# Hybrid decoder step on one core: a new order of the attention stage, with the prompt's bias added by VectorE

### What is the reference?

```python
h_n = rmsnorm(h, g_pre);  z = h_n @ w_in           # q k v gate_a | indexer q k w | HGRN q f i gate | merges
# A: indexer scores choose at most 256 keys of each query (bias 0 or -BIG), 8 heads of 64
s = einsum('bthd,btkhd->bthk', q, k_sel) * HEAD_DIM ** -0.5
p = softmax(where(valid, s, -inf));  att = einsum('bthk,btkhd->bthd', p, v_sel)
# B: HGRN2, chunked: S = exp(last) * S + kd^T v;  o = q*exp(cum) @ S + causal(q k decay) @ v
mixed = sigmoid(ma) * ((att * silu(ga)) @ w_a) + sigmoid(mb) * ((rmsnorm(o) * silu(hg)) @ w_b)
h = h + rmsnorm(mixed @ w_out, g_post);  h = h + sigmoid(h @ w_pg) * (p_i @ w_pp)
```

### What does the change do?

1. The prompt's bias products (and the bf16 identity) go. VectorE has a new step `R` for each head step: it adds scores (PSUM) and `mb_p` into `Pp`, signals `att_biased`, and takes the negated maximum from there. The scale 1/8 goes into the copy of q. ScalarE's exp works in place in `Pp`. The next Q waits for `att_biased` instead of `att_exp`.
2. The order: `A` of pair m - 2 stands in round m (it was m - 1), the two R are early in a round and the two N at its end. The samples' S and V stand one chunk later, behind the P of the next chunk, and the sample's exp is split into two halves.
3. The ring: banks 4 to 6 in rounds with i of 4 or more, and banks 1 and 3 besides in the others; each step waits for the last step in its own bank.
4. SP loads two key pages ahead of the K stores and six ahead of the V stores; the decay rows are loaded once the last samples' scores and the last Q that reads the same columns are done.
5. The nine value tiles are turned one at a time between the groups of levels 0 and 1.

```diff
@@ -85,7 +85,6 @@
-        identb = take(64).bitcast(bf16)
@@ -217,8 +216,8 @@
-        smx, (snm, srs, sri) = xf(8), [xf(1) for _ in range(3)]
-        n_near = (Z - Y - 3 * SEQ - 2 * SEQ - 2 * HP * 512 - PTC * 512 - SK - P - 27) // AW
+        smx, srs, (snm, sri) = xf(8), xf(2), [xf(1) for _ in range(2)]
+        n_near = (Z - Y - 3 * SEQ - 2 * SEQ - 2 * HP * 512 - PTC * 512 - SK - P - 28) // AW
@@ -513,11 +512,15 @@
-                    smp_plan += [("K", b, g) for g in range(4 * c, min(4 * c + 4, NPG))]
-                if b >= 1 and c == 0 and b >= 2:
+                    for g in range(4 * c, min(4 * c + 4, NPG)):
+                        smp_plan += [("K", b, g)] + ([("X", b - 1, 1)] if b >= 1 and g == 1 else [])
+                if (b, c) == (BS, 0):
+                    smp_plan += [("X", b - 1, 1)]
+                if c == 0 and b >= 2:
...
-                smp_plan += ([("P", b - 1, c)] if b >= 1 else []) + ([("S", b, c)] if b < BS else [])
-                smp_plan += [("V", b - 1, c)] if b >= 1 else []
+                smp_plan += [("P", b - 1, c)] if b >= 1 else []
+                for x in ([c - 1] if c else []) + ([c] if c == n_pch - 1 else []):
+                    smp_plan += ([("S", b, x)] if b < BS else []) + ([("V", b - 1, x)] if b >= 1 else [])
@@ -536,27 +539,27 @@
-        for m in range(NM + 1):
-            if m < NM:
-                plan += [("Q", m, 0), ("E", 2 * m, 0)]
+        for m in range(NM + 2):
+            now = m < NM
+            plan += [("Q", m, 0), ("R", 2 * m, 0)] if now else []
+            plan += [("A", m - 2, 0)] if m >= 2 else []
+            before = 1 <= m <= NM
+            if m > NM:
+                break
+            plan += turns(2 * m - 2) if before else []
+            plan += [("R", 2 * m + 1, 0)] if now else []
+            some(2)
+            plan += [("E", 2 * m, 0)] if now else []
...
-            plan += turns(2 * m - 2) if m else []
-            if m < NM:
-                plan += [("E", 2 * m + 1, 0)]
+            plan += [("E", 2 * m + 1, 0)] if now else []
+            plan += turns(2 * m - 1) if before else []
...
-            if m < NM:
-                plan += [("N", 2 * m, 0)]
-            plan += turns(2 * m - 1) if m else []
-            some(2)
-            if m < NM:
-                plan += [("N", 2 * m + 1, 0)]
-            plan += [("A", m - 1, 0)] if m else []
+            plan += [("N", 2 * m, 0), ("N", 2 * m + 1, 0)] if now else []
...
-        NRING = 3
@@ -567,7 +570,18 @@
-        ring_at = list(ring_no)
+        RING_LONG, RING_SHORT = [4, 5, 6], [4, 5, 6, 1, 3]
+        ring_bank_no, before_in_bank, borrowed, latest, turn = {}, {}, {}, {}, {}
+        of_round = -1
+        for e in plan:
+            if e[0] == "Q":
+                of_round += 1
+                borrowed[of_round] = [latest.pop(b) for b in (1, 3) if b in latest]
+            if e in ring_no:
+                m = min(of_round, NM - 1)
+                free = RING_LONG if att_pairs[m][0] >= 4 else RING_SHORT
+                b = min(free, key=lambda b_: turn.get(b_, -1))
+                ring_bank_no[e], before_in_bank[e], latest[b], turn[b] = b, latest.get(b), e, ring_no[e]
@@ -612,7 +626,7 @@
-            return bank(4 + ring_no[e] % NRING)
+            return bank(ring_bank_no[e])
@@ -747,32 +761,38 @@
+            for b in range(NGB):
+                sp.wait_ge(sem(f"gate_stored{b}"), 16 * len(range(b, NK, NGB)))
+            for x in range(2):
+                page_load(sp, kpage[x], ck, 0, x, sem(f"kpage_load{x}"))
...
-            for n in (seg["v"][1] - 1, seg["v"][1] - 2):
-                sp.wait_ge(*freed(n))
-            store(v_p[0, 0].rearrange("(i p) h d -> p i (h d)", p=P), VN[:, 0:QT, :])
-            store(v_s[0].rearrange("b t h d -> (b t) (h d)"), VN[0:NS, QT, :])
...
-            for b in range(NGB):
-                sp.wait_ge(sem(f"gate_stored{b}"), 16 * len(range(b, NK, NGB)))
...
+                    if n < 2:
+                        continue
...
+                    if n == NKP - 1:
+                        for n_ in (seg["v"][1] - 1, seg["v"][1] - 2):
+                            sp.wait_ge(*freed(n_))
+                        store(v_p[0, 0].rearrange("(i p) h d -> p i (h d)", p=P), VN[:, 0:QT, :])
+                        store(v_s[0].rearrange("b t h d -> (b t) (h d)"), VN[0:NS, QT, :])
...
+            sp.wait_ge(sem("ring2_full"), ring_no["S", BS - 1, n_pch - 1] + 1)
+            for h in range(HH):
+                sp.wait_ge(sem("att_scores"), 2 * max(m + 1 for m in range(NM) if att_pairs[m][1] == h))
+                sp.dma_start(dec[:, h, :], gates_d[slab["f"] + h]).then_inc(sem("hg_decay_rows"), 16)
...
-            for h in range(HH):
-                sp.dma_start(dec[:, h, :], gates_d[slab["f"] + h]).then_inc(sem("hg_decay_rows"), 16)
@@ -869,7 +889,6 @@
-            run(nc.gpsimd.tensor_copy(identb, ident), s_)
@@ -1203,26 +1222,23 @@
-                    pe.wait_ge(sem("att_exp"), 2 * m)
+                    pe.wait_ge(sem("att_biased"), 2 * m)
...
+                    if c:
+                        for e in borrowed[m]:
+                            pe.wait_ge(*ring_kept(e))
...
-                        mm(bank(2 * e, 2)[:, c:c + w], qT[p0:p0 + 64, k, P * i:P * i + P],
-                           KT[p0:p0 + 64, k, c:c + w], start=True, stop=False)
-                for e in range(2):
-                    for c in range(0, nk, 512):
-                        w = min(512, nk - c)
-                        last = mm(bank(2 * e, 2)[:, c:c + w], identb, mb_p[:, moff[i] + c:moff[i] + c + w],
-                                  start=False, stop=True)
-                    last.then_inc(sem("att_scores"), 1)
+                        last = mm(bank(2 * e, 2)[:, c:c + w], qT[p0:p0 + 64, k, P * i:P * i + P],
+                                  KT[p0:p0 + 64, k, c:c + w], start=True, stop=True)
+                        if c + w == nk:
+                            last.then_inc(sem("att_scores"), 1)
...
-                r = ring_no[e]
-                if r >= NRING:
-                    pe.wait_ge(*ring_kept(ring_at[r - NRING]))
+                if before_in_bank[e]:
+                    pe.wait_ge(*ring_kept(before_in_bank[e]))
...
-            pe.wait_ge(sem("causal_bias"), 1)
@@ -1268,8 +1284,8 @@
-                    if x == 0:
-                        pe.wait_ge(sem("smp_exp"), b + 1)
+                    if x in (0, 2):
+                        pe.wait_ge(sem("smp_exp"), 2 * b + 1 + x // 2)
@@ -1293,7 +1309,7 @@
-            for e in ring_at[-2 * NRING:]:
+            for e in latest.values():
@@ -1326,10 +1342,12 @@
-                if l < 0:
-                    pe.wait_ge(sem("hg_value_rows"), 16 * HH)
-                    for i in range(TILES):
-                        turn_values(i)
+                    if l in (0, 1):
+                        if (l, g) == (0, 0):
+                            pe.wait_ge(sem("hg_value_rows"), 16 * HH)
+                        turned = l * len(groups) + g
+                        if turned < TILES:
+                            turn_values(turned)
@@ -1576,8 +1594,8 @@
-                    run(A(d0, p0, ACT.Copy), ch)
-                    run(A(d1, p1, ACT.Copy), f)
+                    run(A(d0, p0, ACT.Copy, scale=HD ** -0.5), ch)
+                    run(A(d1, p1, ACT.Copy, scale=HD ** -0.5), f)
@@ -1595,7 +1613,7 @@
-            run(A(ki_new, kiT[:, SEQ:NT], ACT.Copy), sem("idx_new_high"))
+            run(A(ki_new, kiT[:, SEQ:NT], ACT.Copy), sem("ki_kept"))
@@ -1695,13 +1713,13 @@
-                    if b >= NPP:
-                        act.wait_ge(sem("ring2_full"), ring_no[turns(b - NPP)[-1]] + 1)
-                    run(A(Pp[b % NPP][:, 0:nk], bank(2 * (b % 2), 2)[:, 0:nk], ACT.Exp, bias=nm[:, b % 4:b % 4 + 1],
-                          scale=HD ** -0.5, accum_out=rsum[:, b % 4:b % 4 + 1]), sem("att_exp"))
+                    p_ = Pp[b % NPP][:, 0:nk]
+                    run(A(p_, p_, ACT.Exp, bias=nm[:, b % 4:b % 4 + 1],
+                          accum_out=rsum[:, b % 4:b % 4 + 1]), sem("att_exp"))
...
-                    run(A(Psm, Psm, ACT.Exp, bias=snm, scale=HD ** -0.5, accum_out=srs), sem("smp_exp"))
+                    p_ = Psm[:, 0:SK // 2] if x == 0 else Psm[:, SK // 2:SK]
+                    run(A(p_, p_, ACT.Exp, bias=snm, accum_out=srs[:, x:x + 1]), sem("smp_exp"))
@@ -1848,7 +1866,7 @@
-            dve.wait_ge(sem("idx_new_high"), 1)
+            dve.wait_ge(sem("ki_kept"), 4)
@@ -1958,26 +1976,32 @@
+            dve.wait_ge(sem("causal_bias"), 1)
...
-                if kind == "E":
-                    nk, q = P * (att_steps[b][0] + 1), b % 4
+                if kind == "R":
+                    i, p_ = att_steps[b][0], Pp[b % NPP]
+                    nk = P * (i + 1)
...
-                    run(V.tensor_reduce(mx[:, q:q + 1], bank(2 * (b % 2), 2)[:, 0:nk], AX.X, ALU.max), ch)
```

(17 more changed lines are left out.)

### What does the profiler show before the change?

How to read it: one execution, slowest core, us unless ns; L and a number is a source line. 1 busy time by engine, 2 the same in 40 slices (tenths; PEclk the granted TensorE clock), 3 DMA queues, 4 the chain that set the end, 5 groups by cost and what they waited for, 6 DMA issues and landing times.

```text
span 1643.2 us, 30734 instructions
## 1 busy us (share of the span) xinstructions
PE 1525.4 (93%) x11514; PEld 1380.4 (84%) x11514; DVE 1003.7 (61%) x1708; ACT 514.3 (31%) x975; POOL 487.9 (30%) x455
## 2 busy tenths in 40 slices
PE   5999999999999999998888888887899899998999
PEld 5988989999999999997555555555799799998998
DVE  5457544899999999401656566663796458009432
ACT  5346454112140101021344445443103701334111
POOL 6321242354433323250112112211264252233110
PEclk9999999999999999999889999998999999999999
DMA  6021232023333331013665666652404543303211
GB/s 214 5 73 53 72 97 82 35 86 106 106 122 106 106 118 52 27 55 108 217 204 182 210 232 214 200 183 67 161 1 133 179 145 127 122 27 110 67 35 36
DMA packets 116757, 183.78 MB, mean 112 GB/s; under 512 B 23105, under 2 KB 76162, under 8 KB 116610
## 3 DMA queue, kind: packets, MB, share of 16 engines
q1 hardware_dynamic: 104834, 146.69, 26.8%
q0 software_dynamic: 11776, 35.14, 6.7%
HBM read 147.95 MB, written 33.83 MB: 111 GB/s over the span
## 4 chain that ended last, share of the span: by engine, by line
PE 78%; DVE 9%; issue 4%; ACT 4%; SPq 2%; DMA 2%; POOL 1%; ACTq 0%; DVEq 0%; POOLq 0%
PE PS L1039 26%; PE PS L1444 13%; PE PS L1046 6%; PE PS L1110 6%; PE PS L1080 4%; PE PS L1253 3%; PE PS L1308 2%; PE PS L1245 2%; PE PS L1211 2%; PE PS L1265 2%; ACT buf L1706 1%; PE PS L1289 1%; DVE buf L1967 1%; PE PS L1236 1%; DVE buf L2022 1%
## 5 line engine op out<-in xcount | busy, mean ns | idle before, releaser
L1915 DVE TENSOR_SCALAR_CACHE_REDUCE buf<-buf,buf 128x384 f32<-128x384 f32 (+6 forms) x224 | 243.4, 1152 | 1.1
L1039 PE MATMUL PS<-hn_lo,w_hi 128*128 128x384 f32 x720 | 235.0, 326 | 0.0
L1039 PE MATMUL PS<-hn_hi,w_lo 128*128 128x384 f32 x720 | 234.8, 326 | 0.0
L1039 PE MATMUL PS<-hn_hi,w_hi 128*128 128x384 f32 x720 | 234.7, 326 | 0.0
L868 POOL CAST w_hi<-buf 128x2048 fp32r<-128x2048 f32 (+2 forms) x43 | 75.0, 1744 | 466.5 <-DMA buf<-in_w_in_dram 146.0
L869 POOL TENSOR_TENSOR w_lo<-buf,w_hi 128x2048 fp32r<-128x2048 f32 (+2 forms) x43 | 181.3, 4217 | 3.5
L647 POOL DMA_DIRECT2D buf<-in_cache_v_dram x128 | 70.1, 547 | 329.1 <-PE PS L1289 211.4
L1444 PE MATMUL PS<-w_hi,mix_hi 128*128 128x256 f32 (+1 forms) x576 | 164.6, 286 | 2.7 <-DVE mix_lo L2093 2.7
L1444 PE MATMUL PS<-w_lo,mix_hi 128*128 128x256 f32 (+1 forms) x576 | 162.9, 283 | 0.0
L1444 PE MATMUL PS<-w_hi,mix_lo 128*128 128x256 f32 (+1 forms) x576 | 162.8, 283 | 0.0
L1039 PEld LDWEIGHTS PS<-hn_hi,w_hi 128*128 128x128 f32 x720 | 135.2, 188 | 0.0
(11 more groups left out here) (284 smaller groups left out, 3527.7 us busy)
## 6 DMA issues: line engine op xcount, KB each, us to landing
buf<-in_cache_k_dram SPq DMA_DIRECT2D x128, 256.0 KB, 4.1
buf<-in_cache_v_dram POOLq DMA_DIRECT2D x128, 256.0 KB, 4.1
buf<-in_w_in_dram SPq DMA_DIRECT2D x26, 1024.0 KB, 6.0
gates_scratch<-buf SPq DMA_DIRECT2D x40, 544.0 KB, 2.9
buf<-gates_scratch SPq DMA_DIRECT2D x40, 544.0 KB, 4.9
buf<-in_x_prompt_dram SPq DMA_DIRECT2D x16, 512.0 KB, 4.1
out_dram<-buf SPq DMA_DIRECT2D x34, 128.0 KB, 1.7
out_dram<-buf SPq DMA_DIRECT2D x2, 2048.0 KB, 7.4
```

What stands on the lines that cost most here:

```text
L1039: last = mm(ps[0:min(w, P), 512 * j:512 * j + tn], wt[:, k, P * half:min(w, P * half + P)], xt_[:, k, t0:t0 + tn], start=m == 0, stop=m == ...
L1915: run(V.tensor_scalar(marks[j][0:r], v, t, None, op, ALU.add, accum_out=CN[0:r, j:j + 1]), ch, wait=j == NJ - 1)
```

### How long did it take before?

| | |
|---|---|
| three runs | 1651.32 us median (1647.07 to 1652.93) |
| profiled execution | 1644.84 us, of it 1643.2 in the span of the profile |
| TensorE busy | 1525.4 us (93%), weight loads 1380.4 |
| VectorE busy | 1003.7 us (61%) |
| ScalarE busy | 514.3 us (31%) |
| GpSimd busy | 487.9 us (30%) |
| mean granted TensorE clock | 0.978 of full |
| HBM read and written | 147.95 and 33.83 MB |

### What was predicted before the run?

No engine is full; the attention was taken as a chain of hand-overs bound by its order. From 1644.84 us, -51.5 (attention) and -5 (HGRN part) give 1588.3; adding the 6.5 between profiled run and median gives 1595, range 1568 to 1628.

### Faster or slower?

Run time went down by 3.3%.

The changed kernel takes 1595.23 us (median of 4 runs, 1592.72 to 1596.80) against 1649.72 for the kernel before; the ratio is 0.9667, 95% interval 0.9643 to 0.9692. The forecast was 1595 in a range of 1568 to 1628. (The median before was 1651.32 when the prediction was made; a fourth run made it 1649.72.) Its profiled execution took 1593.75 us with a span of 1592.1, so 51.1 less than before in the span.

What follows compares the result with a forecast made beforehand.

Steps and rivals of the forecast that it cites:

- stage: The attention: front, seven sample periods and end together take 332 us against 383.5, a saving of 51.5.
- HGRN part: Behind the attention: VectorE's waits for decay rows (3.46 us) and behind value turning (1.70) go; 4 to 6 saved, 5 taken.
- front: Attention start to the first sample exp: earlier key page loads give 39 us instead of 42.8, ends 37 and 43.
- seven periods: Sample periods of four rounds: 35.3 us of TensorE work plus 3.4 of waits, 38.7 each against 45.0.
- end of the stage: From the last sample exp to the attention's end: 22 us against 25.7, ends 20 and 26.
- layout of the rounds: One long and one short round: long waits 0.8 us for the odd page's bank, 1.1 for transposed weights; short 0.0 to 0.8.
- bias move: Prompt softmax: TensorE loses 1.95 us a period, 15.6 in all; VectorE rises from 217.9 to about 256.6, just under TensorE.
- Rival A: VectorE becomes the bound if its add costs as the predicated copy does: stage 365, total 1628 us; chance 0.14.
- Rival B: No waits left in the attention: period 36, front 37, end 20, stage 309, total 1571 us; chance 0.08.
- Rival C: Slower by TensorE's clock: over 115 us more at 0.50 gives the saving back, 150 us gives 1670; chance 0.07.
- Rival D: No change of 0.3%: waits only move to banks held by VectorE, 3.5 us in each long round; chance 0.05.
- Signs: Attention trace: exps every 38 to 40 us, TensorE near 300, L1253 idle under 10, add 1.09, VectorE near 257, clock 0.97.

Runs made afterwards that it cites:

- e9: Changed kernel with the sample's first half exp one step later, behind the copy of the next sample's first page, the second behind page 2: 1578.47 us, ratio 0.9554.
- e8: Changed kernel with the second head's transposes, and so ScalarE's copy of them, one place ahead of the second exp: 1588.31 us, ratio 0.9608.
- e6: Changed kernel with SP's load order of before, value stores ahead of all key pages: 1599.12 us, ratio 0.9681.
- e1: Changed kernel with the prompt's bias products back on TensorE and VectorE's add turned into a copy: 1609.3 us, ratio 0.9729.
- e2: Changed kernel's order, ring, loads and HGRN part, but the prompt's softmax as before, with bias products on TensorE and no adds: 1596.29 us, ratio 0.9653.
- e3: Kernel before with the bias move alone, keeping the old order, three banks and old loads: 1673.09 us, ratio 1.0114.
- e12: Changed kernel with a pair's value products back at the end of the next round, as before: 1621.39 us, ratio 0.9808.
- e7: Changed kernel with decay rows loaded behind the last ring step and the nine value tiles turned together, as before: 1604.54 us, ratio 0.9702.
- e4: Changed kernel with three ring banks in every round, banks 1 and 3 not lent in short rounds: 1615.33 us, ratio 0.9773.

### Why was the prediction right, and which of its steps were not?

**The total** fell on the forecast, but its closeness is luck. Terms missed in opposite directions. And from profile to profile the forecast was 1588.3 and 1593.75 was measured: 3.3 us of the 5.4 in the stage, 3.1 in the later start, 1.0 back from the HGRN part. I had then added 6.5 us, by which the profiled execution before lay under its median; the one after lies only 1.5 under its own. So 5 us of this term made up for the other 5.

| term | predicted, us | measured, us |
|---|---|---|
| front, to the first sample exp | 39 | 33.8 |
| seven periods | 7 x 38.7 = 271 | 7 x 40.15 = 281.1 |
| end of the stage | 22 | 20.6 |
| stage | 332 | 335.4 |
| HGRN part, saved | 5 | 6.0 |

*The period* was 1.45 us too short, since I laid out two of its four rounds. The other long round has the sample's exp ahead of a page's copy on ScalarE; the 2.15 us there alone are more than what was missing. Over the seven periods (802.5 to 1082.7) TensorE is idle for 4.6 us a period, where I had 3.4, and busy for 35.4, as I had it (35.3), but at a mean clock below 1.00 in four of the seven; the three at 1.00 have 34.3. With that wait gone, e9 is 16.7 us shorter, more than the 10 us that seven periods were off. The layout of the rounds that I did do held: 1.18 against 1.1 us and 0.31 against 0.8, and e8 moved the first away.

*The front* was too long. e6 gives its loads 4.5 us of stage, near the 3.8 that I took for the front in all; the rest comes from the order, for which I had taken nothing there: with the old loads it is 37.2 us (765.8 to 803.0) against 42.8 before.

*The bias move* is the step that was weakest, though it did not move the total. I booked 1.95 us less of TensorE in each period, and by its busy time put VectorE just under TensorE. e1 confirms the first: 16.7 us of stage. e1 against e2 speaks against reading the second as hidden: the 48 us on VectorE cost 15 of stage, 12.5 by the runs. A VectorE that is busy 256 of 335 us is not hidden here. My layout did have 0.8 us of wait for it in each of 16 long rounds, 12.8 in all, near the 15; but the round shown waits 0.31, and 11.4 of the 15 are slower products, which my sum left to the range. I never asked what the period would be without both sides. e2 is that question, and e3 shows the error at its worst: alone, in the old order, the move costs 24.6 us of stage.

*Rival A* (VectorE the bound through a dear add): the add costs 1.09 us at 896 columns, exactly the reduction's price, so its condition did not hold, though e2 shows that VectorE's longer steps do cost time. *Rival B*'s period of 36 was not reached by the changed kernel; e9's time of 1578.5 lies just inside B's range (1563 to 1580), by a further change of the order. *Rival C* did not come: the granted clock was 0.95 in the stage against 0.93, but short of the 0.97 that I named as a sign. The rule quoted from the Trainium skill (TensorE: Matmul & The Clock Gate, on cycling through PSUM banks) has something for it in these traces: e3, e12, the changed kernel and e9 have stage clocks of 0.88, 0.92, 0.95 and 0.98, lower where TensorE waits more. But waits alone don't settle it: the period of 39.9 us shown above has 5.3 us without TensorE work, one wait of 2.15 us among them, and is at 1.00, while the same wait stands ahead of 0.60, 0.61, 0.79 and 0.79 in four other periods. What decides it stays open. The row that I set against C was also a favourable one: the seven periods of the kernel before (from 808.3, 45.0 us each) have clocks of 0.92, 0.89, 0.92, 1.00, 0.96, 0.96 and 1.00. *Rival D* was wrong: the waits did not just move.

*Signs.* The new add at 1.09 us, VectorE busy at 256, no wait for decay rows, no long waits for pages inside a period: as stated. TensorE busy 291.8 (near 300 was said). L1253's idle under 10 us: wrong, 23.3. The stage's clock at 0.97 or more: wrong, 0.95.

*The HGRN part*: 6.0 measured, 7.1 by e7; the two waits named carry it (3.46 and 1.70 us before, 5.26 and 2.38 in e7). A single profile is a weak witness, but all fourteen agree: from the stage's end to the first product of the merge, the three kernels with the old loads and turns take 131.9 to 134.8 us, the eleven others 125.7 to 130.0, in the mean 5.6 less. What follows takes 362.0 in nearly all.

### What carries over to other kernels?

When engines hand work to each other through a small ring of banks, first move the step that is late in a queue (a long add or exp ahead of a short copy), and only then ask which engine should have the arithmetic: here the same bias move cost 1.1% in the old order and nothing in the new one. Price a move between engines by building each side alone; equal and opposite terms hide in a sum that comes out right. Lay out every round of a period, not one of each size: moving the step behind the missed wait was worth another 1.2%. All of this is from one kernel.

### What did the runs show of the hardware?

VectorE adds an fp32 tensor in PSUM and a bf16 one in SBUF into SBUF at the speed of a plain copy out of PSUM: 1.092 against 1.091 us at 128x896. ScalarE's exp from SBUF takes 1.042 us at 896 columns against 1.007 from PSUM, 0.035 us more. And with the same instructions TensorE's busy time in the stage was 284.1 us in e9 and 302.4 in e4, at granted clocks of 0.98 and 0.94: two orders of the same work differ by 18.3 us in the speed of the products alone. The same code differs too: e12's four executions took 1616.0 us at a mean clock of 0.984 and 1621.2 to 1621.7 at 0.975 to 0.978.
